# Attention of a hybrid encoder layer: inverse sums applied after the value product, the sink as a column, split gates, four buffers of relative rows

## The chip, the cores and the metric

The program runs on the 8 cores of one Trainium2 chip (two dies, cores 0 to 3 and 4 to 7). Each core computes its own slice of tokens and no core waits for another. A time is the device time of the slowest core in microseconds. The kernel before takes 1210.17 us, the median of three runs (1207.6 to 1225.73).

## What is computed

One layer: an FFN, then a mixer of two attention branches, then a second FFN and a gated embedding. The part that matters here is the mixer's attention:

```python
# branch A: 8 query heads, window of own chunk and 2 before, relative bias, learned sink per head
s = einsum(q, k) * scale + bias;  s = where(valid, s, NEG)
m = maximum(s.max(-1), sk)
p = exp(s - m)
w = p / (p.sum(-1) + exp(sk - m))
o_a = einsum(w, v)
# branch B: 8 heads, causal, bias from cumulative forget logs
s = einsum(q, k) * scale + decay;  s = where(k_pos <= q_pos, s, NEG)
o_b = einsum(softmax(s), v)
# merge
g_a, g_b = split(sigmoid(h @ w_gate))
x += (g_a * (o_a @ w_a) + g_b * (o_b @ w_b)) @ w_out
```

Each core owns 136 tokens (`OWN`), handled as two parts of 68 rows (`ROWS`). Everything is float32.

## The kernel before

Each engine has its own program, written out in order; engines meet only at semaphores. After the first FFN and the projections of keys, values and queries comes the attention, then merge, second FFN and embedding. In the attention there are 16 items (`ITEMS`): 8 of branch A (4 pairs of heads times 2 parts, 392 keys), then 8 of branch B (1024 keys). An item holds two heads. One gate product goes with each item: 8 matmuls of 136 columns with a weight unit of 512 KB (`gate`, 16 of them).

- **TensorE (PE)**, `attention` of the tensor block: for item i it issues the scores of item i+1 (`scores`, L807), then transposes of item i's weights (`turn`, L821; 2 groups of 4 in A, 4 in B), the gate product i+1 (`gate`, through `plain_unit`, L740), then the value product of item i (`weigh`, L838). Scores i+1 wait until the scores of item i have been read. `turn` waits for `weights_done`. `merge` starts at L887.
- **VectorE (DVE)**: `tops` adds the bias to the scores and finds the row maximum (negated) in one step (L1660, one per head) and, in A, subtracts the maximum from the sink (L1664). Then `inverses`: per head it waits for the exponents, in A adds the sink's exponent to the sum (L1672), takes the reciprocal (L1675) and scales the weights with it (L1678). Then it copies the gate out of PSUM (L1690). Items 8 and 9 also carry two late pieces of head norm (`head_norm`, `LATE`).
- **ScalarE (ACT)**: `exponents` (L1200, with the row sums; in A also the sink, L1206), `copies` of the transposed weights out of PSUM (L1215), `outputs`: copy of the value product to `o_t` (L1222).
- **GpSimd (POOL)**: `masks` adds the mask to the relative rows (A, L1845) or to the forget rows (B, L1852), one instruction per head, ahead of `tops`.
- **SP** issues all loads, in order, in one queue: in the projections `beside_job` (L1973) does extra loads beside job j; in the attention the loop over items loads relative rows (`load_bias`, L1963, two DMAs of 68 rows x 392), gate weights (`load_plain`, L1938), forget rows of a pair (`load_f_keys`, 68 rows x 2048) and the mask of branch B (`mask_b_t`, 68 rows x 2048). Relative rows have two buffers, so `load_bias(i + 2)` waits until item i's scores are read. Ten slots hold weight units; unit n+10 waits for the use of unit n.

Of the kernel before, what the change touches and what calls it, by code (L numbers as in the profile page):

```python
# [139 lines left out]
LATE = 2  # L140
NORM_PIECES = [(r, 0, None) for r in range(N_ROUNDS - 1)] + [(N_ROUNDS - 1, c, c + CW // 2) for c in (0, CW // 2)]
# [25 lines left out]
GATE_BANK, TURN_BANK, PV_BANK = 7, 4, 6  # L167

# [6 lines left out]
def build(nc, x_t, ffn_units, split_units, plain_units, f_weights, gains, head_gains, b_forget, sinks, rel_table,  # L175
          constants, buckets_hot, keep, reset, mask_a, mask_b, cache_ak, cache_av, cache_bk, cache_bv, cache_logf, ple_t,
          y_out, ka_out, va_out, kb_out, vb_out, logf_out):
    with ExitStack() as ctx:
# [49 lines left out]
        sink_exp, _ = tensor("sink_exp", [ROWS, 2, 2])  # L228
# [56 lines left out]
        head_root, nxt = tensor("head_root", [P, 2, CW], nxt)  # L285
        mask_a_1, nxt = tensor("mask_a_1", [ROWS, WIN], nxt)
# [20 lines left out]
        f_keys, nxt = tensor("f_keys", [ROWS, 2, 2, TOK], x_at)  # L307
        given_v, nxt1 = tensor("given_v", [P, PAST // P, 512], nxt)
# [3 lines left out]
        added_a, _ = tensor("added_a", [ROWS, 2, 2, WIN], nxt)  # L312
# [112 lines left out]
        added_a_in = [sem("added_a_in0"), sem("added_a_in1")]  # L425
# [7 lines left out]
        sink_sum = sem("sink_sum")  # L433
        exp_done = sem("exp_done")
        den_done = sem("den_done")
        inv_done = sem("inv_done")
        weights_done = sem("weights_done")
# [105 lines left out]
        def _(pe):  # L543
# [267 lines left out]
            def turn(i, n):  # L811
                branch, pair, part = ITEMS[i]
                h, b0 = TURNS[branch][n]
                use = FIRST_TURN[i] + n
                width = WIN_BLOCK if branch == "a" else P
                pe.wait_ge(weights_done, 2 * i + h + 1)
                if use >= 2:
                    pe.wait_ge(turn_done, use - 1)
                for b in range(4):
                    keys = slice(width * (b0 + b), width * (b0 + b + 1))  # L820
                    mm = pe.transpose(psum[0:width, TURN_BANK + use % 2, ROWS * b:ROWS * (b + 1)], probs[:, i % 2, h, keys],  # L821
                                      ident[0:ROWS, 0:ROWS])
                mm.then_inc(turn_full, 1)

            def weigh(i):
# [3 lines left out]
                if i >= 2:  # L829
                    pe.wait_ge(o_done, i - 1)  # L830
# [11 lines left out]
            def gate(n):  # L842

                if n:
                    pe.wait_ge(gate_read, n)
                else:

                    pe.wait_ge(head_root_done, N_ROUNDS)
                plain_unit(U_GATES + n, psum[:, GATE_BANK, 0:OWN], lambda k: h_own[:, k, :]).then_inc(gate_full, 1)

            def attention():
                scores(0)
                gate(0)

                pe.wait_ge(psum_free, E_MIX)
                for i in range(N_ITEMS):

                    more = i + 1 < N_ITEMS
# [103 lines left out]
        def _(act):  # L962
# [233 lines left out]
            def exponents(i, h):  # L1196
                branch, pair, part = ITEMS[i]
                n = WIN if branch == "a" else TOK
                act.wait_ge(score_read, 2 * i + h + 1)
                op = act.activation(probs[:, i % 2, h, 0:n], probs[:, i % 2, h, 0:n], ACT.Exp, bias=neg_top[:, i % 2, h:h + 1],  # L1200
                                    scale=-1.0, accum_out=row_sum[:, i % 2, h:h + 1])
                if branch == "b":
                    op.then_inc(exp_done, 1)
                elif h == 1:
                    act.wait_ge(sink_sum, i + 1)
                    act.activation(sink_exp[:, i % 2, :], sink_exp[:, i % 2, :], ACT.Exp).then_inc(exp_done, 2)  # L1206
# [11 lines left out]
            def outputs(i):  # L1218
                branch, pair, part = ITEMS[i]
                tile = pair + (PAIRS if branch == "b" else 0)  # L1220
                act.wait_ge(pv_done, i + 1)
                act.activation(o_t[:, tile, ROWS * part:ROWS * (part + 1)], psum[:, PV_BANK, 256 * (i % 2):256 * (i % 2) + ROWS],  # L1222
                               ACT.Copy).then_inc(o_done, 1)

            def attention():
                for h in range(2):
                    exponents(0, h)
                for i in range(N_ITEMS):
                    if i:
                        outputs(i - 1)  # L1230
                    for h in range(2):
                        copies(i, h)
                    if i + 1 < N_ITEMS:
                        for h in range(2):
                            exponents(i + 1, h)
                outputs(N_ITEMS - 1)
# [66 lines left out]
        def _(dve):  # L1303
# [341 lines left out]
            def tops(i):  # L1645

                branch, pair, part = ITEMS[i]
                if i >= 2:
                    pe_done = FIRST_TURN[i - 1]
                    dve.wait_ge(turn_full, pe_done)  # L1650
                for h in range(2):
                    dve.wait_ge(score_full, 2 * i + h + 1)
                    dve.wait_ge(added_done, 2 * i + h + 1)
                    if branch == "a":
                        out, got = probs[:, i % 2, h, 0:WIN], psum[0:ROWS, 2 * h, 0:WIN]
                        more, start = added_a[:, i % 2, h, :], neg_sink[0:ROWS, pair, h:h + 1]
# [5 lines left out]
                if branch == "a":  # L1662
                    dve.wait_ge(score_read, 2 * i + 2)
                    dve.tensor_tensor(sink_exp[:, i % 2, :], sink[0:ROWS, pair, :], neg_top[:, i % 2, :], ALU.add).then_inc(sink_sum, 1)  # L1664

            def inverses(i):

                branch, pair, part = ITEMS[i]
                for h in range(2):
                    dve.wait_ge(exp_done, 2 * i + h + 1)  # L1670
                    if branch == "a":
                        dve.tensor_tensor(row_sum[:, i % 2, h:h + 1], row_sum[:, i % 2, h:h + 1], sink_exp[:, i % 2, h:h + 1],  # L1672
                                          ALU.add).then_inc(den_done, 1)
                        dve.wait_ge(den_done, 2 * i + h + 1)
                    dve.reciprocal(row_inv[:, i % 2, h:h + 1], row_sum[:, i % 2, h:h + 1]).then_inc(inv_done, 1)  # L1675
                    dve.wait_ge(inv_done, 2 * i + h + 1)
                    weights = probs[:, i % 2, h, 0:WIN if branch == "a" else TOK]
                    dve.tensor_scalar(weights, weights, row_inv[:, i % 2, h:h + 1], None, ALU.mult).then_inc(weights_done, 1)  # L1678

            def attention():  # L1680
# [3 lines left out]
                for i in range(N_ITEMS):  # L1684
# [3 lines left out]
                    inverses(i)  # L1688
                    dve.wait_ge(gate_full, i + 1)
                    dve.tensor_copy(gates[:, i, :], psum[:, GATE_BANK, 0:OWN]).then_inc(gate_read, 1)  # L1690

# [79 lines left out]
        def _(pool):  # L1771
# [64 lines left out]
            def masks():  # L1836

                for i, (branch, pair, part) in enumerate(ITEMS):
                    for h in range(2):
                        if branch == "a":  # L1840
                            if i == 0:
                                pool.wait_ge(mask_a_in, 32)
                            pool.wait_ge(added_a_in[i % 2], 32 * (i // 2 + 1))
                            out = added_a[:, i % 2, h, :]
# [21 lines left out]
        def _(sp):  # L1866
# [96 lines left out]
            def load_bias(i):  # L1963
                branch, pair, part = ITEMS[i]
                if i >= 2:
                    sp.wait_ge(score_read, 2 * (i - 1))
                for h in range(2):
# [3 lines left out]
                    sp.dma_start(added_a[:, i % 2, h, :], src).then_inc(added_a_in[i % 2], 16)  # L1971

            def beside_job(j):  # L1973
# [9 lines left out]
                elif j == 7:  # L1983
                    load_f_keys(1)
# [3 lines left out]
                elif j == 13:  # L1988
                    sp.wait_ge(bias_saved, 16 * 8)
                    load_bias(0)  # L1990
                    load_bias(1)
                    for part in range(2):
                        sp.dma_start(mask_a_t[part][:], mask_a[:, part, :]).then_inc(mask_a_in, 16)
# [53 lines left out]
            for i in range(N_ITEMS):  # L2047
                if i + 2 < FIRST_B:
                    load_bias(i + 2)
# [7 lines left out]
                if i == 4:  # L2057
# [192 lines left out]
```

## Time and profile before

| | |
|---|---|
| median of 3 runs | 1210.17 us |
| profiled run, its time | 1210.98 us |
| its span (core 6, the slowest) | 1209.2 us |
| spans of the cores | 1174.5 to 1209.2 us |
| busy in the span, PE / DVE / ACT / POOL | 95% / 68% / 38% / 38% |
| PE busy, 882 to 905 us (most of branch A) | 19.14 of 23 |
| PE busy, 905 to 930 us | 15.73 of 25 |
| PE busy, 930 to 960 us (branch B) | 20.10 of 30 |
| PE busy, 960 to 1004 us (branch B) | 38.49 of 44 |
| PE busy, 1004 to 1209 us (merge to end) | 201.61 of 205 |

How to read the rows below. A row of the timeline has the start in us, the duration in us, engine, line, operation, output <- inputs, the shape of one, xcount (instructions run together in that row), and in brackets the idle time of the engine just before it with what ended it. A float32 matmul shows as two MATMUL instructions. PEld is the load of weights into TensorE, SPq the issue of a DMA. A row of the waits names who waited for whom: total us, times, longest us. A row of the windows has the stretch, its length, busy time and instructions of PE, PEld, DVE, ACT and POOL, the granted TensorE clock (1.00 is full), the mean busy share of the 16 DMA engines and GB/s.

### The profile page before, as it was taken

How to read it: one execution, taken by the hardware profiler on the slowest of the kernel's cores; microseconds unless marked ns; L12 is line 12 of the kernel's file. 1: busy time of each engine (PE TensorE's matmuls, PEld its weight loads, DVE VectorE, ACT ScalarE, POOL GpSimd, SP SyncE). 2: the span in 40 equal slices, each digit the busy share in tenths (PEclk: the TensorE clock that was granted, in tenths of full speed). 3: DMA queues.
4: the chain of work that ended last, by engine and by line, in shares of the span. 5: the costliest groups of instructions: out<-in, count | busy, mean ns of one | idle time of the engine just before them, and what ended most of it. 6: DMA issues, size and time to landing. Idle time of an engine off the chain costs nothing.

```text
span 1209.2 us, 19694 instructions; the slowest of 8 cores (1174.5 to 1209.2 us)
## 1 busy us (share of the span) xinstructions
PE 1148.3 (95%) x7972; PEld 1048.3 (87%) x7972; DVE 819.4 (68%) x1217; ACT 462.9 (38%) x852; POOL 455.1 (38%) x315
## 2 busy tenths in 40 slices
PE   8989999999999799999999998999985789999998
PEld 6989999999998799999999996777864569999998
DVE  5877777777779777777777769657875993222203
ACT  4544444444453444444444447032242442100002
POOL 2655555555512355555545527021224550000000
PEclk8999999999999899999999999999998899888889
DMA  8232333233322233222222321234545626777784
GB/s 258 86 97 101 105 105 105 105 105 105 119 76 86 70 105 105 104 97 94 94 102 105 123 88 54 72 107 149 195 123 137 164 83 199 221 233 241 225 229 140
DMA packets 46450, 154.60 MB, mean 128 GB/s; under 512 B 5652, under 2 KB 8796, under 8 KB 45764
## 3 DMA queue, kind: packets, MB, share of 16 engines
q1 hardware_dynamic: 46104, 153.24, 39.8%
q8 instruction: 64, 1.05, 0.4%
q14 instruction: 26, 0.21, 0.1%
q10 hardware_dynamic: 256, 0.10, 0.0%
HBM read 148.08 MB, written 6.35 MB: 128 GB/s over the span
## 4 chain that ended last, share of the span: by engine, by line
PE 71%; DVE 17%; issue 4%; ACT 3%; DMA 2%; POOL 2%; SPq 0%; DVEq 0%; ACTq 0%; POOLq 0%
PE psum L546 52%; PE psum L740 15%; DVE head_root L1607 3%; DVE probs L1678 2%; DVE gate_lo L481 1%; PE psum L887 1%; DVE h_lo L1309 1%; DVE other_lo L481 1%; DVE probs L1660 1%; DMA gate_raw<-ffn_units 1%; ACT probs L1200 1%; DVE k_t L1609 1%; PE psum L712 1%; DVE row_sum L1672 1%; DMA x<-x_t 1%
## 5 line engine op out<-in xcount | busy, mean ns | idle before, releaser
L546 PE MATMUL psum<-h_hi,other_hi 128*128 128x256 f32 x608 | 174.9, 288 | 11.3 <-DVE other_lo L493 6.2
L546 PE MATMUL psum<-h_hi,gate_hi 128*128 128x256 f32 x608 | 173.9, 286 | 5.1 <-DVE b_lo L1340 2.6
L546 PE MATMUL psum<-h_lo,other_hi 128*128 128x256 f32 x608 | 173.6, 286 | 0.0
L546 PE MATMUL psum<-h_hi,other_lo 128*128 128x256 f32 x608 | 173.6, 285 | 0.0
L546 PE MATMUL psum<-h_lo,gate_hi 128*128 128x256 f32 x608 | 173.1, 285 | 0.0
L546 PE MATMUL psum<-h_hi,gate_lo 128*128 128x256 f32 x608 | 173.0, 285 | 0.0
L1416 DVE SCALAR_TENSOR_TENSOR x<-psum,x 128x512 f32<-128x512 f32 x176 | 117.7, 681 | 22.0 <-PE psum L546 21.9
L546 PEld LDWEIGHTS psum<-h_hi,other_hi 128*128 128x128 f32 x608 | 118.1, 194 | 14.2 <-DVE other_lo L493 6.4
L546 PE MATMUL psum<-hid_hi,w_hi 128*128 128x512 f32 x320 | 125.1, 391 | 0.0
L546 PE MATMUL psum<-hid_lo,w_hi 128*128 128x512 f32 x320 | 124.7, 390 | 0.0
L546 PE MATMUL psum<-hid_hi,w_lo 128*128 128x512 f32 x320 | 124.5, 389 | 0.0
L1795 POOL TENSOR_TENSOR hid_lo<-prod,hid_hi 128x256 fp32r<-128x256 f32 x80 | 66.1, 857 | 151.5 <-ACT hid_hi L1022 124.7
L546 PEld LDWEIGHTS psum<-h_hi,gate_hi 128*128 128x128 f32 x608 | 117.9, 194 | 6.0 <-DVE b_lo L1340 2.8
L546 PEld LDWEIGHTS psum<-h_lo,other_hi 128*128 128x128 f32 x608 | 118.3, 194 | 0.7
L546 PEld LDWEIGHTS psum<-h_hi,other_lo 128*128 128x128 f32 x608 | 118.2, 194 | 0.0
L546 PEld LDWEIGHTS psum<-h_lo,gate_hi 128*128 128x128 f32 x608 | 117.9, 194 | 0.1
L546 PEld LDWEIGHTS psum<-h_hi,gate_lo 128*128 128x128 f32 x608 | 117.7, 194 | 0.0
L481 DVE TENSOR_TENSOR other_lo<-other_raw,other_hi 128x1024 fp32r<-128x1024 f32 x80 | 116.9, 1465 | 0.7 <-POOL other_raw L526 0.7
L740 PE MATMUL psum<-h_own,plain 128*128 128x136 f32 x736 | 104.9, 307 | 7.9 <-DMA plain<-plain_units 7.9
L740 PEld LDWEIGHTS psum<-h_own,plain 128*128 128x128 f32 x736 | 101.9, 216 | 9.3 <-issue 8.1
L1004 ACT ACTIVATE steps<-psum 128x256 f32<-128x256 f32 x120 | 45.5, 379 | 140.6 <-PE psum L546 137.8
L473 ACT ACTIVATE gate_hi<-gate_raw 128x1024 fp32r<-128x1024 f32 x80 | 75.4, 947 | 50.6 <-DMA gate_raw<-ffn_units 42.2
(270 smaller groups left out, 2413.6 us busy)
## 6 DMA issues: line engine op xcount, KB each, us to landing
plain<-plain_units SPq DMA_DIRECT2D x69, 512.0 KB, 4.7
gate_raw<-ffn_units SPq DMA_DIRECT2D x44, 512.0 KB, 4.6
other_raw<-ffn_units SPq DMA_DIRECT2D x44, 512.0 KB, 4.5
w_raw<-ffn_units SPq DMA_DIRECT2D x44, 512.0 KB, 3.3
w_raw<-plain_units SPq DMA_DIRECT2D x31, 512.0 KB, 4.5
raw<-plain_units SPq DMA_DIRECT2D x10, 512.0 KB, 5.1
x<-x_t SPq DMA_DIRECT2D x16, 256.0 KB, 10.6
w_raw<-split_units SPq DMA_DIRECT2D x7, 512.0 KB, 4.2
```

The source lines that it names most:

```text
L473: act.activation(pair_hi[slot][:, first:first + n, :], pair_raw[slot][:, first:first + n, :], ACT.Copy).then_inc(pair_hi_done, 1)
L481: dve.tensor_tensor(pair_lo[slot][:, first:first + n, :], pair_raw[slot][:, first:first + n, :], pair_hi[slot][:, first:first + n, :].bitc ...
L546: mm = pe.matmul(out, w, m, start=first and n == 0, stop=last and n == 2, skip_group_check=onto)
L712: mm = pe.matmul(psum[0:40, ev % BANKS, 0:n], wf_hi[:, k, :], h[:, k, c0:c0 + n], start=k == i == 0, stop=k == KD - 1 and i == 1)
L740: mm = pe.matmul(out, weights[:, n * P:(n + 1) * P], moving(k), start=first and n == 0, stop=last and n == len(tiles) - 1)
L887: mm = pe.matmul(psum[:, bank, col:col + OWN], weights[:, k * P:(k + 1) * P], o_t[:, k, :], start=k % PAIRS == 0, stop=k % PAIRS == PAIRS - 1)
L1004: act.activation(steps[:, step, :], psum[:, (e + PAIR_BANK[step]) % BANKS, 0:HN], ACT.Copy).then_inc(step_read, 1)
L1200: op = act.activation(probs[:, i % 2, h, 0:n], probs[:, i % 2, h, 0:n], ACT.Exp, bias=neg_top[:, i % 2, h:h + 1], scale=-1.0, accum_out=ro ...
L1416: dve.scalar_tensor_tensor(x[:, n, c0:c0 + HALF], psum[:, (e + n) % BANKS, :], half, x[:, n, c0:c0 + HALF], ALU.mult, ALU.add).then_inc(ps ...
L1607: dve.reciprocal(inverse_root, inverse_root).then_inc(head_inv_done, 1)
L1678: dve.tensor_scalar(weights, weights, row_inv[:, i % 2, h:h + 1], None, ALU.mult).then_inc(weights_done, 1)
L1795: pool.tensor_tensor(part(lo, n), part(prod2, n), part(hi, n).bitcast(F32), ALU.subtract).then_inc(hid2_lo_done, 1)
```

## The change

1. `inverses` no longer scales the weights. It is one reciprocal for both heads, placed inside `tops` of the next item between its two heads. `turn` waits for the exponents (`exp_done`) only.
2. New on TensorE: `spread(i)`, two matmuls that put the inverse sums of item i, as a broadcast stationary operand times the identity, into PSUM as 128 x 68; ScalarE copies them to SBUF (`spread_read`). `outputs` moves from ScalarE to VectorE and is a product of the value product with that copy. `weigh` waits for the copy.
3. The sink of branch A is a 393rd column: VectorE copies its negated value behind the scores, and one exponent with its row sum covers it; L1664, L1672 and L1206 go.
4. `gate` is issued in two halves of 4 matmuls, one after each head's transposes.
5. Relative rows have four buffers (`A_RING`). The loads of items 0 to 3 go beside jobs 10 to 13, the A masks to job 7. `load_f_keys(1)` moves from job 7 to item 6 of the attention, behind a wait for item 6's scores, since the buffers now share its place. The B mask is loaded at item 2 instead of 4.

```diff
+            def spread(i):
+                pe.wait_ge(inv_done, i + 1)
+                if i:
+                    pe.wait_ge(o_done, i)
+                col = 256 * (i % 2) + INV_COL
+                for h in range(2):
+                    mm = pe.matmul(psum[HD * h:HD * (h + 1), PV_BANK, col:col + ROWS],
+                                   row_inv[:, i % 2, h:h + 1].to_broadcast([ROWS, HD]), ident[0:ROWS, 0:ROWS], start=True, stop=True)
+                mm.then_inc(spread_full, 1)
...
                 for i in range(N_ITEMS):
...
                     if more:
                         scores(i + 1)
-                    for n in range(len(TURNS[ITEMS[i][0]])):
-                        turn(i, n)
-                    if more:
-                        gate(i + 1)
+                    for h in range(2):
+                        for n in range(per_head):
+                            turn(i, per_head * h + n)
+                        if h:
+                            spread(i)
+                        if more:
+                            gate(i + 1, h)
                     weigh(i)
...
             def inverses(i):
+                dve.wait_ge(exp_done, 2 * i + 2)
+                dve.reciprocal(row_inv[:, i % 2, :], row_sum[:, i % 2, :]).then_inc(inv_done, 1)
+
+            def outputs(i):
...
+                dve.wait_ge(pv_done, i + 1)
+                dve.tensor_tensor(o_t[:, tile, ROWS * part:ROWS * (part + 1)], psum[:, PV_BANK, col:col + ROWS],
+                                  inv_cols[:, i % 2, :], ALU.mult).then_inc(o_done, 1)
...
                     tops(i)
...
-                    inverses(i)
                     dve.wait_ge(gate_full, i + 1)
                     dve.tensor_copy(gates[:, i, :], psum[:, GATE_BANK, 0:OWN]).then_inc(gate_read, 1)
+                    if i:
+                        outputs(i - 1)
...
             for i in range(N_ITEMS):
-                if i + 2 < FIRST_B:
-                    load_bias(i + 2)
+                if i + A_RING < FIRST_B:
+                    load_bias(i + A_RING)
+                if i == 6:
+                    sp.wait_ge(score_read, 2 * 7)
+                    load_f_keys(1)
...
-                if i == 4:
+                if i == 2:
                     sp.dma_start(mask_b_t[:], mask_b).then_inc(mask_b_in, 16)
```

## Rows read from the trace of the kernel before

**Rows 1.** Waits, core 6, 880 to 1004 us.

```profile
PEld psum L821 <- DVE probs L1678: 30.7, 26, 5.2
```

**Rows 2.** Timeline of TensorE, core 6: one item of branch A.

```profile
910.95 0.88 PE L807 MATMUL psum<-ka_t,q_t 64*68 64x392 f32 x4
...
914.60 0.69 PE L838 MATMUL psum<-probs_t,va_tok 98*64 98x68 f32 x16
...
915.22 0.88 PE L807 MATMUL psum<-ka_t,q_t 64*68 64x392 f32 x4
```

**Rows 3.** Timeline of TensorE, core 6: one item of branch B.

```profile
994.20 1.94 PE L807 MATMUL psum<-k_t,q_t 64*68 64x512 f32 x8
...
996.07 0.71 PE L821 MATMUL psum<-consts,probs 68*128 68x68 f32 x8
...
997.11 0.73 PE L821 MATMUL psum<-consts,probs 68*128 68x68 f32 x8 [0.33 <-ACT probs_t L1215]
...
997.68 2.07 PE L740 MATMUL psum<-h_own,plain 128*128 128x136 f32 x16
...
1000.77 0.71 PE L821 MATMUL psum<-consts,probs 68*128 68x68 f32 x8
```

**Rows 4.** Timeline of TensorE, core 6: first A scores, first B scores, first merge product.

```profile
882.40 0.88 PE L807 MATMUL psum<-ka_t,q_t 64*68 64x392 f32 x4
...
929.91 1.94 PE L807 MATMUL psum<-k_t,q_t 64*68 64x512 f32 x8 [0.51 <-DVE neg_top L1660]
...
1004.22 2.00 PE L887 MATMUL psum<-o_t,plain 128*128 128x136 f32 x15 [0.32 <-ACT o_t L1222]
```

**Rows 5.** The same three on core 1.

```profile
884.46 0.88 PE L807 MATMUL psum<-ka_t,q_t 64*68 64x392 f32 x4
...
927.82 1.94 PE L807 MATMUL psum<-k_t,q_t 64*68 64x512 f32 x8 [0.61 <-DVE neg_top L1660]
...
1002.52 3.97 PE L887 MATMUL psum<-o_t,plain 128*128 128x136 f32 x32 [0.32 <-ACT o_t L1222]
```

**Rows 6.** Spans and mean granted clocks of the cores.

```profile
core 1: 1207.7 us, clock 0.952
```

**Rows 7.** Timeline, core 6: POOL's bias sums, VectorE's scaling beside them and alone.

```profile
968.25 5.10 POOL L1852 TENSOR_TENSOR added<-f_keys,mask_b_t 68x1024 f32<-68x1024 f32 x2 [3.19 <-DVE neg_top L1660]
...
971.25 2.65 DVE L1678 TENSOR_SCALAR probs<-probs,row_inv 68x1024 f32<-68x1024 f32 x1
...
993.35 0.75 DVE L1678 TENSOR_SCALAR probs<-probs,row_inv 68x1024 f32<-68x1024 f32 x1
```

**Rows 8.** Timeline, core 6: unit 7's load, gate 7, the first reduction of item 7.

```profile
905.41 0.36 SPq L1942 DMA_DIRECT2D plain<-plain_units  x1
...
924.75 3.97 PE L740 MATMUL psum<-h_own,plain 128*128 128x136 f32 x16 [7.94 <-DMA plain<-plain_units]
...
928.19 0.62 DVE L1660 CUSTOM_DVE_ANT_0 probs<-psum,added_a,neg_sink 68x392 f32<-68x392 f32 x1 [11.67 <-POOL added_a L1845]
```

**Rows 9.** Timeline, core 6, late in branch B: exponent, reduction, output copy.

```profile
993.03 1.15 ACT L1200 ACTIVATE probs<-probs,neg_top 68x1024 f32<-68x1024 f32 x1
...
996.27 1.22 DVE L1660 CUSTOM_DVE_ANT_0 probs<-psum,added 68x1024 f32<-68x1024 f32 x1 [0.81 <-issue]
...
1003.94 0.23 ACT L1222 ACTIVATE o_t<-psum 128x68 f32<-128x68 f32 x1 [0.96 <-PE psum L838]
```

**Rows 10.** Windows of 2 us, core 6: only 68-row loads left; all kinds of loads.

```profile
866.00:868.00 2.00, 2.00 (x16) 1.88 (x15) 2.00 (x1) 0.00 (x0) 0.00 (x0) 1.00 0.27 100
...
914.00:916.00 2.00, 2.00 (x26) 1.22 (x25) 1.18 (x7) 0.98 (x4) 0.00 (x0) 1.00 1.07 242
```

**Rows 11.** Windows, core 6: a stretch of the first FFN; second FFN.

```profile
400.00:720.00 320.00, 318.11 (x2224) 299.63 (x2225) 243.87 (x337) 143.97 (x247) 156.94 (x117) 0.99 0.28 97
...
1050.00:1100.00 50.00, 50.00 (x361) 50.00 (x360) 12.95 (x48) 3.80 (x12) 0.00 (x0) 0.81 0.78 239
```

**Rows 12.** Windows, core 4: second FFN.

```profile
1050.00:1100.00 50.00, 50.00 (x434) 50.00 (x433) 15.40 (x56) 4.44 (x14) 0.00 (x0) 1.00 0.82 283
```

More of the change, by code:

```diff
@@ new lines, in gate @@
+            def gate(n, part):
+                u = U_GATES + n
+                weights = plain[SLOT_OF[u]]
+                if part == 0:
+                    if n:
+                        pe.wait_ge(gate_read, n)
+                    else:
+                        pe.wait_ge(head_root_done, N_ROUNDS)
+                    pe.wait_ge(plain_in[SLOT_OF[u]], 16 * NTH_USE[u])
+                for k in range(KD // 2 * part, KD // 2 * (part + 1)):
+                    mm = pe.matmul(psum[:, GATE_BANK, 0:OWN], weights[:, k * P:(k + 1) * P], h_own[:, k, :], start=k == 0,
+                                   stop=k == KD - 1)
+                    if k == 0:
+                        mm.then_inc(plain_used, 1)
+                if part == 1:
+                    mm.then_inc(gate_full, 1)
@@ L1197, in exponents @@
                 branch, pair, part = ITEMS[i]
[L1198 removed]
+                n = WIN + 1 if branch == "a" else TOK
                 act.wait_ge(score_read, 2 * i + h + 1)
[L1200 to L1206, printed above, removed]
+                if branch == "a":
+                    act.wait_ge(sink_put, i + 1)
+                act.activation(probs[:, i % 2, h, 0:n], probs[:, i % 2, h, 0:n], ACT.Exp, bias=neg_top[:, i % 2, h:h + 1],
+                               scale=-1.0, accum_out=row_sum[:, i % 2, h:h + 1]).then_inc(exp_done, 1)
             def copies(i, h):
@@ L1216, in copies, with spread_read @@
                                    psum[0:width, TURN_BANK + use % 2, 0:4 * ROWS], ACT.Copy).then_inc(turn_done, 1)
[L1218 to L1223, printed above, removed]
+            def spread_read(i):
+                col = 256 * (i % 2) + INV_COL
+                act.wait_ge(spread_full, i + 1)
+                act.activation(inv_cols[:, i % 2, :], psum[:, PV_BANK, col:col + ROWS], ACT.Copy).then_inc(inv_copied, 1)
             def attention():
@@ L1650, in tops @@
                     dve.wait_ge(turn_full, pe_done)
+                if branch == "a":
+                    dve.tensor_copy(probs[:, i % 2, :, WIN:WIN + 1].rearrange("p h n -> p (h n)"),
+                                    neg_sink[0:ROWS, pair, :]).then_inc(sink_put, 1)
                 for h in range(2):
+                    if h and i:
+                        inverses(i - 1)
                     dve.wait_ge(score_full, 2 * i + h + 1)
@@ L1655, in tops @@
                         out, got = probs[:, i % 2, h, 0:WIN], psum[0:ROWS, 2 * h, 0:WIN]
-                        more, start = added_a[:, i % 2, h, :], neg_sink[0:ROWS, pair, h:h + 1]
+                        more, start = added_a[:, i % A_RING, h, :], neg_sink[0:ROWS, pair, h:h + 1]
                     else:
@@ L1983, in beside_job @@
                 elif j == 7:
-                    load_f_keys(1)
+                    sp.wait_ge(bias_saved, 16 * 8)
+                    for part in range(2):
+                        sp.dma_start(mask_a_t[part][:], mask_a[:, part, :]).then_inc(mask_a_in, 16)
                 elif j == 9:
@@ L1987, in beside_job @@
                     sp.dma_start(vb_out, v_tok[:]).then_inc(kv_out, 16)
[L1988 to L1993, printed above, removed]
+                elif j in (10, 11, 12, 13):
+                    load_bias(j - 10)
             for m in range(KD):
```

60 lines of the change are left out of this document (22 added, 38 removed).

## The prediction, made before the changed kernel was run

> **What bounds the kernel now.** Read the page's busy shares first: TensorE (PE) is nearly full in all slices but a few near 900 to 1000 us. That is attention; nothing else is edited, so only there can time be won. Second, look at the list of waits for that stretch: its longest entry on TensorE's side is the first transpose of an item waiting for VectorE (DVE) to scale the weights [rows 1]. Third, take single items from the timelines. One undisturbed item of branch A runs from its successor's scores to the next scores in 915.22 - 910.95 = 4.27 us, and TensorE is never idle in it for long [rows 2]: scores 0.88, value product (weigh) 0.62, a gate product of 2.0 like the one in [rows 3], and transposes the rest, 0.77. One undisturbed item of branch B takes 1000.77 - 994.20 = 6.57 us, with a hole of 0.33 for ScalarE's copies [rows 3]. Fourth, compare with what the stage takes: on core 1 it lasts 43.4 us from the first A scores to the first B scores and 74.7 from there to the first merge product [rows 5]; on core 6, 47.5 and 74.3 [rows 4]. Eight items at 6.57 would be 53. So attention is not bound by work of TensorE, but by two interruptions.
>
> The first is VectorE's scaling of the weights. The same 68x1024 TENSOR_SCALAR takes 0.75 us with POOL idle and 2.65 while POOL's bias sums run [rows 7]; there are two in each B item, on the way from exponent to transpose. The second is at item 7, where the weights of gate 7 land 7.94 us late and the relative rows 11.67 us late [rows 8].
>
> **The change, part by part.**
>
> *Scaling moved behind the value product.* Gone: 16 TENSOR_SCALARs of 392 and 16 of 1024, and the small sink operations. Added for each item: two products of 68 columns that spread the inverse sums (spread), one ScalarE copy of 128x68 (the old output copy took 0.23 [rows 9]) and the output as a product on VectorE, which replaces that copy. The eight value products of an A item take 0.62 [rows 2], so two of like shape take 0.16; above, the whole 0.62 bounds it. I take 0.16 as the shape is the same. Items on TensorE become 4.27 + 0.16 = 4.43 (A) and 6.57 - 0.33 + 0.16 = 6.40 (B): the second half of the gate now lies between the two transposes, where the wait for the copies was.
>
> Is everything else hidden under these periods? In a B item, VectorE's first reduction can start 2.07 after the scores do (994.20 to 996.27) and takes 1.22 [rows 3, 9]; with a reciprocal of one column a head the inverses are ready at about 3.4. TensorE reaches spread after scores 1.87, four transposes 0.57, half a gate 1.0 and four more 0.57 [rows 3]: at 4.0. Cover 0.6. Then ScalarE's read (0.23, behind the last copies) must be ready when the second half gate ends, 1.0 after spread; it follows at about 0.8. Cover 0.2. Exponents of the next item, 2 x 1.15 on ScalarE, end at about 7.4 [rows 9]; the next item's first transpose comes at 8.3 and needs only the first of them. POOL's two sums take 5.10 [rows 7], under 6.40. All are hidden, two of them barely. If the covers fail, see the third rival.
>
> The new wait of weigh for the copied inverses stands in front of the next scores; of spread for the inverses in front of the half gate, so VectorE's gate copy would be late after it. On VectorE the inverses of an item now stand behind the first reduction of the next; only spread waits for them.
>
> *Sink as one more column.* One column more to exponentiate, one tiny copy: nothing, under the A period.
>
> *Four buffers of relative rows.* Loads of items 0 to 3 move into the projections, past the SP queue's weight loads there, two issues each; those loads wait for finished projections anyway, so nothing. Items 4 to 7 are asked for three items ahead instead of one, which takes the 11.67 us of item 7 away [rows 8]. But what is late next is the queue: the 544 KB mask moves from i = 4 to i = 2, ahead of gate unit 5. At 866 to 868 us, when only 68-row loads were left, the DMA share was 0.27 at 100 GB/s, that is four of sixteen engines at 25 GB/s each; with full-height loads beside them, all sixteen moved 242 GB/s, 15 each [rows 10]. A 68-row load therefore puts a quarter of its bytes on each of four engines. From the first new issue to gate 5 these four must move 3 x 52 (rows of items 4 to 6) + 136 (mask) + 3 x 32 (gate units) + 12 (saved values) = 400 KB, from about 3 us after the first A scores (scores and gate 0, 0.88 + 2.07; item 0's reductions end below them) until gate 5 at 2.95 + 4 x 4.43 + 1.3 = 22 (its item's scores 0.88 and one head's transposes 0.4 come first). Bounds: at 25 GB/s they end at 19, no stall; in the trace, mask and unit 7 (168 KB on each of the four) took from 905.41 to 924.75 [rows 8], 8.7 GB/s, a stall of 400/8.7 + 3 - 22 = 27. The stage is between these; it has lone 68-row loads most of the time, as at 866, and one burst of three units. I take 18 GB/s, between the 15 and the 25: a stall of 3.
>
> *Page rule.* The Trainium skill, "DMA: Bandwidth & Descriptors", section "Why a DMA increments its semaphore by 16 and not by 1", has the number of engines as the largest divisor, up to 16, of the slowest dimension: four for 68 rows. The trace agrees (0.27); if the bytes were on all sixteen instead, the 400 KB would be some 180 and the stall nothing, 1182.
>
> *Keys' decay rows of pair 1* (f_keys(1)) move from the projections to i = 6, behind a wait for item 6's scores, with gate units 9 to 12 behind it on SP. 136 + 32 KB on the four engines at 15 to 25 GB/s is 7 to 11 us; gate 9 comes 14 later. Nothing.
>
> *The sum.* A: scores and gate 0 (0.88 + 2.07) then 7 x 4.43 = 34.0; plus the stall 3: 37. B: item 7 with B scores 4.43 + 1.0 = 5.4; 7 x 6.40 = 44.8; the last item 3.45 before (1000.77 to 1004.22), now + 1.3, as exponents follow the spread read and no scores cover them: 4.75. Together 55.0, plus 1 for the two late pieces of head norm on VectorE before gate copies 8 and 9 (from nothing to 2.65, the longest that POOL stretches a VectorE step in [rows 7]): 56. Attention 93 on every core. Core 1 had 43.4 + 74.7 = 118.1, so it ends 25.0 earlier: 1207.7 - 25.0 = 1182.7 [rows 5, 6]; core 6 gains 28.8 and is no longer last. The profiled run took 1210.98 for a span of 1209.2, so 1.8 is added: 1184.5, said as 1185. That run lies 0.8 above the median, 1210.17.
>
> **Rivals.**
> 1. *The load queue, not the row buffers, sets branch A.* At 12 GB/s for the four engines: 400/12 + 3 - 22 = 14, 11 more than I took: 1196. For it: 8.7 was seen. Against: that was with four more units queued.
> 2. *The clock.* In the last stage TensorE is busy all the time and core 6 is granted 0.81, between its two levels of 1.2 and 2.4 GHz, while core 4 gets 1.00 in the same stretch; the first FFN, also full, got 0.99 [rows 11, 12]. If the denser attention is granted 0.81, its B part costs 55 x (1/0.81 - 1) = 13: 1198. Against: half-height products and pauses remain. 
> 3. *The inverse chain is not covered.* TensorE to ScalarE and back, 0.23 and the copies before it, as long as two heads' worth of transposes need (0.57), some 0.8 an item: 16 x 0.8 = 13: 1198. For it: a cover of 0.2. Against: all its parts were measured.
> 4. *Slower than before: mask ahead of gate 5.* The mechanism of rival 1, at its place, with the mask served at under 8.5 GB/s, where the stall passes 28 and eats all of the 25. At 8: 400/8 + 3 - 22 = 31, so 1213. For it: the 8.7 of [rows 8]. Against: 25 in [rows 10], and no later units queue behind it as fast.
>
> **How the numbers follow.** Forecast 0.63, its own range 1178 to 1192 (stall 0 to 8, head norm 0 to 2.65, B period 0.1 either way); rival 1 0.17, rival 2 0.08, rival 3 0.07, rival 4 0.05. Range with no more than 2 in 10 left out: 1177 to 1200. Faster by over 2% (about what a measurement of this kernel can tell from no change) means below 1186: some three quarters of the forecast's 0.63, 0.48. Slower by over 2%, above 1234, needs the four engines below 6 GB/s: 0.03. Within 2%: 0.49.
>
> **What would show it.** Right: B scores 6.4 apart without the longer steps that POOL makes now; A scores 4.4 apart; no TENSOR_SCALAR on weights; DVE no longer the releaser of the first transpose; spread 0.16 with no idle before weigh. A stall of a few us at gate 5 for unit 5, and none at item 7. Wrong: TensorE waiting for spread's copy or inverses in each item (rival 3), a granted clock under 1 in attention (rival 2), gates waiting for units in a row (rivals 1, 4). The forecast falls if the last stage, merge to end, is not the 205 us that core 1 has now.

## The result, and the profile after

| | before | predicted | after |
|---|---|---|---|
| median, 20 runs each | 1210.08 us | 1185 (1177 to 1200) | 1193.25 us |
| ratio, 95% interval | | | 0.9867 (0.9838 to 0.9896) |
| core 1: first A scores to first B scores | 43.36 | 37 | 41.45 |
| core 1: first B scores to first merge product | 74.70 | 56 | 59.89 |
| core 1: both | 118.06 | 93 | 101.34 |
| core 1: merge to end | 205.2 | 205 | 205.1 |
| span of core 1 | 1207.7 | 1182.7 | 1191.8 |

The change takes 1.3% off, some 16 us. That lies inside the predicted range of 1177 to 1200 and 8 us above the predicted time, and all 8 of these are in attention. It is 1 us above the forecast's own range (1178 to 1192), and a gain of under 2%, to which the prediction gave 0.49. The profiled run took 1193.6 us. Core 1 (1207.7 before [rows 6]) is now the slowest.

The experiments below ran on other chips, where the last stage took 178 us on most cores and not the 205 of core 1 here, so times are compared by the ratio to the kernel before on the same chip; where a row of the table has no ratio, TensorE was granted a lower clock outside attention in most executions of that run (for runs 9 to 11 also in those of the kernel before), and only the attention stage is compared.

Spans and clocks of the cores, after:

```profile
core 1: 1191.8 us, clock 0.958
...
core 4: 1162.7 us, clock 0.985
```

Waits of core 1 from 885 to 987 us, after:

```profile
DVE gates L1705 <- PE psum L864: 23.5, 14, 7.8
...
POOL added L1871 <- DMA f_keys<-f_cumulative: 11.6, 1, 11.6
...
PE psum L864 <- DMA plain<-plain_units: 5.5, 2, 3.6
```

The 30.7 us for which the transposes waited for VectorE's scaling [rows 1] are gone from the list. VectorE now waits for TensorE's gates, and what TensorE itself waits for is nearly all data: 5.5 us for weight units, in two waits.

Timeline of TensorE, core 1, after: starts of items, and where it stopped.

```profile
885.32 0.88 PE L809 MATMUL psum<-ka_t,q_t 64*68 64x392 f32 x4
...
901.47 0.88 PE L809 MATMUL psum<-ka_t,q_t 64*68 64x392 f32 x4
...
905.88 0.88 PE L809 MATMUL psum<-ka_t,q_t 64*68 64x392 f32 x4
...
910.70 2.15 PE L864 MATMUL psum<-h_own,plain 128*128 128x136 f32 x8 [3.56 <-DMA plain<-plain_units]
...
916.85 0.88 PE L809 MATMUL psum<-ka_t,q_t 64*68 64x392 f32 x4
...
920.14 0.34 PE L849 MATMUL psum<-consts,row_inv 68*64 68x68 f32 x4 [0.82 <-DVE row_inv L1687]
...
926.77 1.94 PE L809 MATMUL psum<-k_t,q_t 64*68 64x512 f32 x8
...
932.25 1.94 PE L809 MATMUL psum<-k_t,q_t 64*68 64x512 f32 x8
...
936.74 1.68 PE L864 MATMUL psum<-h_own,plain 128*128 128x136 f32 x8 [1.90 <-DMA plain<-plain_units]
...
943.80 2.04 PE L809 MATMUL psum<-k_t,q_t 64*68 64x512 f32 x8
...
950.39 1.94 PE L809 MATMUL psum<-k_t,q_t 64*68 64x512 f32 x8
...
956.87 1.94 PE L809 MATMUL psum<-k_t,q_t 64*68 64x512 f32 x8
...
986.66 0.61 PE L911 MATMUL psum<-o_t,plain 128*128 128x136 f32 x3 [0.33 <-DVE o_t L1693]
```

An undisturbed A item takes 905.88 - 901.47 = 4.41, an undisturbed B item 956.87 - 950.39 = 6.48, against 4.27 and 6.57 in [rows 2, 3]. Two items are far longer. The one with gate 5 takes 916.85 - 905.88 = 10.97, and 8 cores of 8 have this wait, of 3.13 to 5.64 us. The one with gate 9 takes 943.80 - 932.25 = 11.55 on this core.

Windows of core 1, after (length, busy time and instructions of PE, PEld, DVE, ACT, POOL, then granted clock, DMA share, GB/s):

```profile
906.00:908.00 2.00, 1.14 (x8) 0.38 (x8) 1.51 (x7) 0.40 (x1) 0.00 (x0) 1.00 0.93 197
908.00:910.00 2.00, 0.00 (x0) 0.00 (x0) 0.03 (x2) 0.00 (x0) 0.00 (x0) 0.98 0.32 107
910.00:912.00 2.00, 1.30 (x6) 1.33 (x7) 0.00 (x0) 0.00 (x0) 0.00 (x0) 0.50 0.27 98
...
914.00:916.00 2.00, 2.00 (x12) 1.75 (x13) 0.12 (x1) 1.21 (x5) 2.00 (x2) 0.50 0.20 80
916.00:918.00 2.00, 2.00 (x25) 1.29 (x24) 1.22 (x3) 0.00 (x0) 2.00 (x2) 0.81 0.00 0
...
920.00:922.00 2.00, 1.86 (x27) 1.66 (x28) 0.91 (x5) 1.43 (x5) 2.00 (x2) 1.00 0.00 0
```

Two things stand here. The share of 0.27 at 98 GB/s is that of the lone 68-row loads in [rows 10]: a share of 0.27 is what four busy engines of sixteen give, so while TensorE waits some twelve have nothing to do. And the granted clock falls to 0.50 behind the pause, the lower of the two levels: the half gate takes 2.15 us there and 1.14 elsewhere. The 0.81 of the window from 916 to 918 is a mean over the change back from 0.50 to 1.00.

Timelines of SP, POOL and VectorE, core 1, after:

```profile
895.51 0.35 SPq L2078 DMA_DIRECT2D mask_b_t<-mask_b  x1
895.90 0.36 SPq L1961 DMA_DIRECT2D plain<-plain_units  x1
...
920.64 0.27 SPq L1980 DMA_DIRECT2D f_keys<-f_cumulative  x1
...
924.09 0.27 SPq L1980 DMA_DIRECT2D f_keys<-f_cumulative  x1
...
914.78 9.28 POOL L1871 TENSOR_TENSOR added<-f_keys,mask_b_t 68x1024 f32<-68x1024 f32 x4
935.64 9.65 POOL L1871 TENSOR_TENSOR added<-f_keys,mask_b_t 68x1024 f32<-68x1024 f32 x4 [11.57 <-DMA f_keys<-f_cumulative]
...
906.15 0.15 DVE L1669 COPY probs<-neg_sink 68x2 f32<-68x2 f32 x1
...
917.11 2.36 DVE L1669 COPY probs<-neg_sink 68x2 f32<-68x2 f32 x1
...
932.98 0.48 DVE L1626 SCALAR_TENSOR_TENSOR k_t<-k_t,head_gain,head_root 128x256 f32<-128x256 f32 x1
...
938.45 2.13 DVE L1626 SCALAR_TENSOR_TENSOR k_t<-k_t,head_gain,head_root 128x256 f32<-128x256 f32 x1
...
940.69 2.40 DVE L1640 SCALAR_TENSOR_TENSOR k_t<-k_t,keep_col,given_k 128x256 f32<-128x256 f32 x1
```

Unit 5 is issued right behind the mask and lets gate 5 start 14.8 us later (895.90 to 910.70). f_keys(1) is asked for at 920.64, when the DMA engines are idle (share 0.00 from 920 to 922), and POOL can use it at 935.64. The last two rows are the late pieces of head norm, which now fall beside POOL's sums.

### The profile page after: what moved, and what is told of

Read it like the earlier page. It is cut to its first block, busy times and chain, and to the rows that moved or that the text cites. A ratio compares the mean times of both kernels' runs of the same rounds, so it can differ in the third digit from the quotient of the medians.

```text
span 1191.8 us, 19791 instructions; the slowest of 8 cores (1153.6 to 1191.8 us)
## 1 busy us (share of the span) xinstructions
PE 1150.7 (97%) x8036; PEld 1050.1 (88%) x8036; DVE 776.7 (65%) x1169; ACT 459.9 (39%) x844; POOL 453.6 (38%) x315
## 4 chain that ended last, share of the span: by engine, by line
PE 79%; DVE 11%; DMA 4%; issue 2%; POOL 2%; ACT 2%; SPq 0%; DVEq 0%; ACTq 0%; POOLq 0%
PE psum L548 55%; PE psum L742 15%; DMA plain<-plain_units 3%; PE psum L864 2%; DVE head_root L1624 2%; PE psum L911 1%; PE psum L809 1%; DVE gate_lo L483 1%; PE psum L839 1%; DVE h_lo L1326 1%; PE psum L823 1%; DVE b_raw L1349 1%; DMA x<-x_t 1%; PE psum L714 1%; DMA gate_raw<-ffn_units 1%
## 5 line engine op out<-in xcount | busy, mean ns | idle before, releaser
L483 DVE TENSOR_TENSOR gate_lo<-gate_raw,gate_hi 128x1024 fp32r<-128x1024 f32 x80 | 87.7, 1150 | 2.4 <-POOL gate_raw L528 2.4
L742 PE MATMUL psum<-h_own,plain 128*128 128x136 f32 x592 | 81.4, 302 | 0.0
```

The lines of the kernel that those rows point to most:

```text
L483: dve.tensor_tensor(pair_lo[slot][:, first:first + n, :], pair_raw[slot][:, first:first + n, :], pair_hi[slot][:, first:first + n, :].bitc ...
L742: mm = pe.matmul(out, weights[:, n * P:(n + 1) * P], moving(k), start=first and n == 0, stop=last and n == len(tiles) - 1)
```

## The experiments

Parts of attention are ranges over the eight cores, A from first A scores to first B scores, B from there to the first merge product.

| run | ratio (95% interval) | A, us | B, us | both, us |
|---|---|---|---|---|
| before, first chip | 1 | 42.0 to 47.5 | 74.3 to 75.9 | 117.6 to 121.8 |
| after, first chip | 0.9867 (0.9838 to 0.9896) | 40.8 to 43.1 | 55.4 to 60.2 | 96.6 to 101.7 |
| 1 scaling only | 0.9852 (0.9833 to 0.9872) | 42.3 to 45.3 | 56.9 to 58.5 | 99.2 to 103.1 |
| 2 queue only | | 45.8 to 48.2 | 67.2 to 69.1 | 113.0 to 117.2 |
| 3 rows in 64 and 4 | 0.9757 (0.9733 to 0.9782) | 33.8 to 34.7 | 55.9 | 89.7 to 90.7 |
| 4 keys early | 0.9829 (0.9813 to 0.9846) | 40.0 to 43.2 | 55.9 | 95.9 to 99.1 |
| 5 after, again | 0.9867 (0.9837 to 0.9898) | 41.0 to 44.5 | 55.3 to 60.4 | 97.1 to 101.9 |
| 6 scaling only, 64 and 4 | | 33.8 to 35.2 | 55.5 to 60.0 | 89.3 to 93.8 |
| 7 mask late | 0.9797 (0.9756 to 0.9839) | 33.8 to 34.7 | 55.8 to 60.1 | 89.6 to 94.8 |
| 8 64 and 4, whole gate | 0.9826 (0.9792 to 0.9860) | 35.2 to 36.5 | 60.0 to 61.6 | 95.2 to 98.0 |
| 9 before, 64 and 4 | | 33.6 to 35.4 | 73.1 to 75.9 | 107.8 to 111.3 |
| 10 mask late, keys early | | 41.3 to 44.5 | 55.9 to 57.4 | 97.2 to 102.0 |
| 11 64 and 4, two moves | | 34.1 to 34.3 | 54.7 | 88.8 to 89.0 |

### What each half of the change brings (1, 2, 5)

Run 1 takes the load queue back to that of before:

```diff
-A_RING = 4
+A_RING = 2
...
                 elif j == 7:
+                    load_f_keys(1)
...
-                if i == 6:
-                    sp.wait_ge(score_read, 2 * 7)
-                    load_f_keys(1)
...
-                if i == 2:
+                if i == 4:
                     sp.dma_start(mask_b_t[:], mask_b).then_inc(mask_b_in, 16)
```

> The changed kernel with the load queue of the kernel before: two buffers of relative rows, the B mask at i = 4, the decay rows of pair 1 back in the projections; scaling, sink column and split gates stay. Theory (the scaling brings the gain, the new queue order moves the wait of branch A from item 7 to gate 5 and adds one at gate 9): on core 1 the A part, from the first A scores to the first B scores, stays at 41 to 44 us with the wait back at item 7, the B part falls from 59.9 to 55 or 56, time 1188 to 1193, so no slower than the changed kernel's 1193. Rival (the four buffers are worth their own part of the gain, about the 7.9 us for which gate 7 waited before): A part 47 or more, time 1198 to 1202.

Run 2 puts the same queue (four buffers, the mask at i = 2, f_keys(1) at i = 6) into the kernel before:

```diff
+A_RING = 4
...
-                if i + 2 < FIRST_B:
-                    load_bias(i + 2)
+                if i + A_RING < FIRST_B:
+                    load_bias(i + A_RING)
+                if i == 6:
+                    sp.wait_ge(score_read, 2 * 7)
+                    load_f_keys(1)
...
-                if i == 4:
+                if i == 2:
                     sp.dma_start(mask_b_t[:], mask_b).then_inc(mask_b_in, 16)
```

> The kernel before with only the new load queue: four buffers of relative rows, B mask at i = 2, A masks and first rows earlier, decay rows of pair 1 at i = 6; the weights are still scaled on VectorE and the gate is whole. Theory (the queue order gives little by itself): A part on core 1 40 to 43 us, B part 74 to 80, time 1207 to 1213, within 0.3% of before. Rival (the queue is worth its own 8 us): time 1198 to 1202.

Run 5 has no edit.

> The changed kernel once more, unaltered, beside the following runs on one chip. Theory (the scaling brings all of the gain, the load queue nothing net): ratio to the kernel before 0.984 to 0.988, within 0.3% of the ratio of the run with the scaling alone (0.9852). Rival (the first chip's last stage hid a gain of the queue): ratio 0.980 or less.

The scaling alone (0.9852) is as fast as the whole change (0.9867, twice). The queue adds nothing on top that the ratios can tell; in attention the cores average 101.0 us in run 1 and 99.8 and 99.3 with the whole change. In run 1 gate 7 waits for its unit on every core, 3.2 to 6.0 us, where gate 5 waits in the changed kernel: the wait was moved. B missed in run 1: 56.9 to 58.5 where I expected 55 to 56, with gate 10 waiting 1.0 to 1.3 us for VectorE on every core. Run 2 missed its parts: A is longer than expected and B shorter. An early mask lets POOL's first B sums run in branch A, so the scaling that they stretch, and the transposes behind it, are now those of item 6 and not of item 7; both parts together are only some 4 us under before. That lies between the nothing of the theory and the 8 us of the rival, and there is no ratio to decide between their times.

### Four engines (3, 6, 9)

The same helper replaces each 68-row load of relative rows, B mask and decay rows; the waits count 16 more for each. Run 3 has it in the changed kernel, run 6 in run 1, run 9 in the kernel before.

```diff
+            def by_64(dst, src, done):
+                for r in (slice(0, 64), slice(64, ROWS)):
+                    sp.dma_start(dst(r), src(r)).then_inc(done, 16)
...
-                    sp.dma_start(mask_b_t[:], mask_b).then_inc(mask_b_in, 16)
+                    by_64(lambda r: mask_b_t[r, :, :], lambda r: mask_b[r, :, :], mask_b_in)
```

> The changed kernel with each load of 68 rows (relative rows, B mask, decay rows) issued as 64 rows and 4 rows; order and bytes are the same. Theory (a 68-row load runs on four of the sixteen DMA engines, and gate 5 and item 10 wait for these four): the wait of gate 5 for its unit falls from 3.56 us on core 1 (3.1 to 5.6 on others) to under 0.5, its slow products with it, the B sum of item 10 starts in time; A part 41.5 to 34 or 35, B part 59.9 to 55 or 56, time 1180 to 1184. Rival (the 100 GB/s is what such strided loads give on any number of engines, or the order alone holds unit 5 back): the wait at gate 5 stays over 3 us, time 1190 to 1195.

> The scaling alone (two buffers of relative rows, B mask at i = 4, decay rows of pair 1 in the projections, as in the run before it), with each 68-row load issued as 64 and 4 rows. Theory (with the loads on all sixteen engines neither more buffers nor an order is needed): A part 33.8 to 36 us, B part 55.9, ratio 0.975 to 0.978, as with four buffers and rows in 64 and 4 (0.9757). Rival (two buffers are too few for an A period of 4.42 in any case): waits for relative rows return in several items, A part over 38, ratio 0.979 or more.

> The kernel before with its 68-row loads (relative rows, B mask, decay rows) issued as 64 and 4 rows and nothing else: the weights are still scaled on VectorE. Theory (the loads take the waits of items 7 to 9, the scaling takes its own in every item, so the two add): A part 37 to 40 us, B part 68 to 72, ratio 0.988 to 0.995. Rival (the late loads were the larger part of what the scaling seemed to cost): A part 36 to 38, B part under 62, ratio under 0.982.

Timeline of TensorE, core 1, run 3:

```profile
907.19 0.88 PE L809 MATMUL psum<-ka_t,q_t 64*68 64x392 f32 x4
...
908.28 1.14 PE L864 MATMUL psum<-h_own,plain 128*128 128x136 f32 x8
...
911.61 0.88 PE L809 MATMUL psum<-ka_t,q_t 64*68 64x392 f32 x4
...
914.59 0.34 PE L849 MATMUL psum<-consts,row_inv 68*64 68x68 f32 x4 [0.51 <-DVE row_inv L1687]
...
936.75 1.19 PE L864 MATMUL psum<-h_own,plain 128*128 128x136 f32 x8 [0.97 <-DVE gates L1705]
```

With the same bytes in the same order, gate 5 has no wait of 0.25 us or more on any core, its first half takes 1.14, and the item 4.42. A is 33.8 us on four cores, under the 34.0 that the sum had without a stall, and B is 55.9 on all eight. The ratio, 0.9757, is the best that was measured: 2.4% off. That the four engines were a condition of the stall is shown by this run, since nothing but the split of the rows was altered (run 7 shows the other, the order). The DMA engines agree: where the changed kernel had a share of 0.32 and 107 GB/s from 908 to 910 us, and lone 68-row loads until 916, run 3 on the same core has:

```profile
908.00:910.00 2.00, 2.00 (x23) 1.85 (x22) 1.24 (x5) 0.70 (x3) 0.40 (x1) 1.00 1.03 391
...
912.00:914.00 2.00, 2.00 (x20) 1.51 (x16) 2.00 (x2) 0.40 (x1) 2.00 (x2) 1.00 0.03 12
```

Run 6 gives the same A with two buffers, so with rows on sixteen engines the four buffers are not needed. Its B is 55.5 to 60.0, a larger spread than expected, and there is no ratio. Gate 10 waits for VectorE, behind head norm: 0.5 to 1.3 us on five cores, whose longest B item is then 7.2 to 8.0, and 2.0 to 2.5 us on the other three, whose longest takes 9.2 to 11.7. Here the keys are early and the mask is late, so late keys are not the only way to bring POOL's sums beside head norm.

Run 9's timeline of TensorE, core 1:

```profile
910.43 0.88 PE L807 MATMUL psum<-ka_t,q_t 64*68 64x392 f32 x4
...
914.38 0.88 PE L807 MATMUL psum<-ka_t,q_t 64*68 64x392 f32 x4
...
926.28 0.44 PE L821 MATMUL psum<-consts,probs 68*98 68x68 f32 x4 [4.31 <-DVE probs L1678]
...
929.14 0.69 PE L821 MATMUL psum<-consts,probs 68*98 68x68 f32 x4 [2.42 <-DVE probs L1678]
```

Here A falls from between 42.0 and 47.5 us to between 33.6 and 35.4, lower than both theories said, and B stays at 73.1 to 75.9, where both had it falling. So late loads were the larger part of what A lost, 8 to 13 us core by core, and nothing that shows in B, whose waits above are for scaling. A start of 2.90 and seven undisturbed items of 914.38 - 910.43 = 3.95 would be 30.6, so 3 to 5 us are still lost in A, on core 1 in short waits for VectorE.

### Order in place of engines (4, 7, 10)

Run 4 puts f_keys(1) back in the projections, with three buffers beside the decay rows:

```diff
-A_RING = 4
+A_RING = 3
...
-        added_a, _ = tensor("added_a", [ROWS, A_RING, 2, WIN], x_at + 4 * 2 * TOK)
+        added_a, _ = tensor("added_a", [ROWS, A_RING, 2, WIN], nxt)
...
                 elif j == 7:
+                    load_f_keys(1)
```

> The changed kernel with three buffers of relative rows in place of four, put beside the decay rows and not over them, and the decay rows of pair 1 back in the projections. Theory (their late load, priced at nothing, costs gate 9, item 10 and a slow clock behind them): the step of POOL that waited 11.57 us for these rows waits no more, B part on core 1 59.9 to 55 or 56, A part as it was or a little other, time 1187 to 1190. Rival (the B part is long by the late pieces of head norm beside POOL's sums, not by the load): B part 59 to 60, time 1192 to 1195.

B is 55.9 on every core, A as it was: with the mask early, the late keys cost B up to 4 us on a core, as the 59.89 of core 1 against 55.91. Over the eight cores B of the changed kernel averages 57.8, and 57.1 in run 5, so the mean cost is 1 to 2 us.

Run 7 puts only the mask back, run 10 joins runs 4 and 7:

```diff
-                if i == 2:
+                if i == 4:
                     sp.dma_start(mask_b_t[:], mask_b).then_inc(mask_b_in, 16)
```

> The changed kernel with the B mask back at i = 4, nothing else. Theory (the 544 KB mask ahead of unit 5 is what gate 5 waits for, and its bytes on four engines have to move at some time): gate 5's wait falls under 0.5 us, and one of 3 to 6 us appears at gate 7 or at the first B items; A part 38 to 43, ratio 0.985 to 0.989. Rival (relative rows of items 4 to 6 hold unit 5, the mask only adds to it): gate 5 still waits over 2 us. Other rival (the order alone was the fault): no wait in its place, A part 34 to 36, ratio 0.979 to 0.981.

> The changed kernel with 68-row loads as they are, but the B mask back at i = 4, three buffers of relative rows beside the decay rows, and the decay rows of pair 1 in the projections: what the two single moves did, together. Theory (each move takes away its own wait, the bytes on four engines fit when they are spread over the stage): A part 33.8 to 35 us, B part 55.9 on all cores, ratio 0.974 to 0.978, like rows in 64 and 4 (0.9757). Rival (three buffers bring back a wait at gate 7, as two did): gate 7 waits 2 us or more, A part 38 to 43, ratio 0.980 to 0.985.

In run 7 my theory fell and the rival with the order held for A: the wait at gate 5 is gone, and gate 7 waits 0.3 us at most. Four engines have time for the mask when it comes behind the last relative rows; what hurt was the mask ahead of unit 5. B is still 55.8 to 60.1 there, with the keys late. In run 10 the rival held too. Timelines of SP and TensorE, core 1, run 10:

```profile
898.67 1.35 SPq L1990 DMA_DIRECT2D added_a<-rel_rows  x2
900.07 0.35 SPq L2076 DMA_DIRECT2D mask_b_t<-mask_b  x1
...
916.16 2.15 PE L864 MATMUL psum<-h_own,plain 128*128 128x136 f32 x8 [5.16 <-DMA plain<-plain_units]
```

The same two issues in run 7:

```profile
894.99 0.64 SPq L1990 DMA_DIRECT2D added_a<-rel_rows  x2
...
896.08 0.35 SPq L2078 DMA_DIRECT2D mask_b_t<-mask_b  x1
```

With three buffers the rows of item 7 wait for one item more, the mask stands behind that wait, both go out about 4 us later, and gate 7 waits 4.0 to 6.7 us. In run 10 SP also issues four more units right behind, but they explain at most 1.7 us: the unit behind the mask lets its gate start 15.2 to 17.3 us after its issue in run 10, and 15.6 on the two cores of run 7 where gate 7 waits at all. It is 14.2 to 17.0 in the changed kernel and in runs 1 and 4, so with 68-row loads what counts is how early that unit goes out. So the fourth buffer does bring something with 68-row loads, but only with the mask late.

### What covers what (8, 11)

Run 8 is run 3 with the gate whole:

```diff
                     for h in range(2):
...
                         if h:
                             spread(i)
-                        if more:
-                            gate(i + 1, h)
+                    if more:
+                        for part in range(2):
+                            gate(i + 1, part)
                     weigh(i)
```

> The changed kernel with rows loaded as 64 and 4, and the gate product whole again, behind the transposes of both heads and spread. Theory (the half gate between the heads covers ScalarE's copies and the inverses; without it TensorE waits for both): in each B item a wait of 0.3 before the second head's transposes and of 0.3 to 0.6 at spread, B period 6.48 to between 6.9 and 7.4, A period 4.42 to between 4.4 and 4.8, time 5 to 10 us over the run with halves (ratio 0.980 to 0.984). Rival (the covers are wide enough without it): periods unchanged, ratio 0.975 to 0.977.

One B item of run 8, TensorE of core 3:

```profile
939.67 1.94 PE L809 MATMUL psum<-k_t,q_t 64*68 64x512 f32 x8
...
942.58 0.72 PE L823 MATMUL psum<-consts,probs 68*128 68x68 f32 x8 [0.33 <-ACT probs_t L1237]
...
946.65 1.94 PE L809 MATMUL psum<-k_t,q_t 64*68 64x512 f32 x8
```

The 0.33 of [rows 3] is back, and the item takes 6.98 in place of 6.48; an A item takes 4.62 in place of 4.42. Without the halves run 3 would give back 0.7% of the kernel's time (0.9826 against 0.9757, on two chips). I had also expected a wait at spread; none shows in a steady B item, and 0.17 of the 0.50 is not idle time that the trace names.

Run 11 is run 3 with two small steps moved:

```diff
-                if branch == "a":
-                    dve.tensor_copy(probs[:, i % 2, :, WIN:WIN + 1].rearrange("p h n -> p (h n)"),
-                                    neg_sink[0:ROWS, pair, :]).then_inc(sink_put, 1)
...
+                    if h == 0:
+                        act.wait_ge(neg_sink_done, 1)
+                        act.activation(probs[:, i % 2, :, WIN:WIN + 1].rearrange("p h n -> p (h n)"), neg_sink[0:ROWS, pair, :],
+                                       ACT.Copy).then_inc(sink_put, 1)
...
+                    if i == FIRST_B + LATE:
+                        head_norm(len(NORM_PIECES) - 1, True)
```

The last line issues, an item later, only the step of the last piece that takes keys from the cache (L1640).

> The changed kernel with rows loaded as 64 and 4, and two steps moved off VectorE's narrow places: the copy of the negated sink to ScalarE, ahead of the exponents, and the last step of the late head norm (keys from the cache) from item 9 to item 10. Theory (the tiny copy, 0.15 us alone, is stretched to over 2 beside POOL's B sums and makes spread wait; the cache step, 2.4 us beside them, makes gate 10 wait): A part 33.8 us on every core (33.8 to 34.7 before), gate 10 waits no more and the B part falls from 55.9 to 54.7, ratio 0.973 to 0.976. Rival (POOL's sums stretch whatever else stands there, so the waits only move): A part up to 34.7 on some cores, B part 55.5 to 56, ratio 0.975 to 0.978.

VectorE, core 1, run 11, the moved step:

```profile
931.05 0.48 DVE L1647 SCALAR_TENSOR_TENSOR k_t<-k_t,keep_col,given_k 128x256 f32<-128x256 f32 x1
```

Away from POOL's sums it takes 0.48 where it took 2.40. Gate 10 waits no more, every B item from item 9 on takes 6.48, and B is 54.7 on all cores. A is 34.1 to 34.3: the spread between cores is gone, but 0.25 us are paid in item 1. Attention takes 89 us, 1 to 2 us less than in run 3; whether the time follows has no ratio here.

## Why the prediction came out 8 us low

**What bounded the kernel.** Right: two interruptions, not TensorE's work. Runs 1, 2 and 9 show them apart.

**The periods.** A was given 4.43 and takes 4.42, B 6.40 and takes 6.48. The A figure owes this to luck, as two errors cancel. The 4.27 of [rows 2] held a wait: the undisturbed item of run 9 takes 914.38 - 910.43 = 3.95. And spread with the halved gate costs 4.42 - 3.95 = 0.47, not 0.16.

**The covers.** They held in steady items, though the two were only 0.6 and 0.2 us. Rival 3 is out; run 8 shows what they rest on.

**The stall at gate 5: the step that failed is "a stall of 3" as a term of the sum.** The transfer was sized well, in part by luck. 400 KB from the first new issue, at 887.43 on core 1, to unit 5 at 910.70 are 17.2 GB/s for each of the four engines; I took 18, a choice between 15 and 25. The idle time was 3.56 for my 3 on this core, and up to 5.64 on others. But A is 41.45 - 33.82 = 7.6 longer than in the undisturbed cores of run 3. The item with the pause gives 10.97 - 4.42 = 6.55 of it: 3.56 idle and 3.0 because the work behind it ran at half the clock (two half gates 2.0 more, the rest in transposes, spread and weigh). I priced the pause by its idle time alone, though [rows 8] have a gate that takes 3.97 behind a pause of 7.94, where that of [rows 3] takes 2.07. The Trainium skill, "TensorE: Matmul & The Clock Gate", Part 1, says that a TensorE left idle is put back to the lower of its two levels and has to work for a while before it is given the upper one. The windows above agree: 1.00, then 0.50 behind 3.56 us of no matmul.

**The rest of A**, about 1.1, is the sink column, which I put at nothing. The copy of 68x2 takes 2.36 beside POOL's B sums, 0.15 alone; the inverses come behind it on VectorE, and spread waited 0.82 for them. Run 11 took this wait away.

**f_keys(1): the step "Nothing" failed.** It cost 59.89 - 55.91 = 4.0 on core 1, and less on most others; that the load is the cause is shown by run 4 (order) and run 3 (engines). Gate 9 did come 14.2 us after the issue (it was ready to start at 934.84), as I said. But I counted 136 + 32 KB on the four engines, as if nothing followed: 136 KB at 25 GB/s would be an estimated 5.4 us, and the engines were idle at the issue, yet it took 15.0. SP issued four units within 2.4 us of it and f_keys(2) 3.5 us after it. An estimate with these, 136 + 4 x 32 + 136 = 400 KB in 15.0 us, gives 27 GB/s, a little above the 25 of [rows 10], so the last of it probably landed later. On core 1 gate 9 then waited 1.90 for its own unit, issued behind f_keys(1), and the slower clock followed. I also looked at gate 9 alone and not at the second user: POOL's sums of items 10 and 11 started late, beside the late head norm, whose steps went from 0.48 to 2.13 and 2.40, so VectorE copied gate 9 late. On core 1 nothing waited for that copy. On cores 6 and 7, where no load is waited for in B, gate 10 waits 2.1 and 2.2 us for it, and a slow clock follows.

**Head norm.** 1 us was taken; run 3 has 7.67 - 6.48 = 1.2.

**The other rivals.** 1 and 4 had the right place, and the wrong size: it took no 12 GB/s to lose 7.6 us. The time, 1193, is nearer to rival 1's 1196 than to my 1185, but by the clock and f_keys(1), which that rival did not have. Rival 2 is out: the granted clock was 0.50 behind pauses and went back to 1.00, not 0.81 through attention. Merge to end stayed at 205.

**The sum, mended.** 1184.5, plus 4.4 in A, 3.9 in B and 0.9 for a later start of attention on core 1 (885.32 for 884.46; starts of the cores lie up to 9 us apart, and no run shows a cause), is 1193.7; the profiled run took 1193.6.

## What to carry to other kernels

Count the bytes of a transfer on each DMA engine and not over all: 68 rows kept four engines busy (share 0.27), the same rows in 64 and 4 left no such stretch in attention, and that helper took another 1.1% off here, beside the change's 1.3%. Judge whether a load is late by all that is issued until it lands, behind it as well as ahead, and for all who use it. A pause of TensorE can cost more than its idle time: behind 3.56 us the slower clock took nearly as much again, while 0.97 us in run 3 lengthened its item by 1.2.

## What the runs showed of the hardware

Behind the 3.56 us pause the clock was 0.50 for about 6 us; it was also 0.50 from 938 to 944 us behind the 1.90 at gate 9, and stayed at 1.00 behind the 0.97 at gate 10 in run 3.

Beside POOL's sums a VectorE copy of 68x2 took 2.36, about as long as one sum (9.28 for four), and a step with two operands in SBUF 2.13 to 2.40 instead of 0.48, while reductions from PSUM stayed at 1.22 and the gate copy from PSUM at 0.30. The Trainium skill, "SBUF — State Buffer", section "Who interferes with whom", says that a VectorE step contends with GpSimd when it reads two operands from SBUF, or when it is a copy in a mode with two ports, and that the one issued first holds the shared ports for its whole instruction. The numbers of this case agree with it.
